# Memory attention: one product over two PSUM banks in place of four, with the reciprocals spread by a zero step

**Profiler page.** One profiled execution on the slowest core, in us unless ns is written; L12 is line 12 of the kernel. 1 busy time (PEld: TensorE's weight loads), 2 busy tenths in 40 slices (PEclk: granted clock), 3 DMA queues, 4 the chain that ended last, 5 costly groups with the idle time before them and its releaser, 6 DMA issues.

```text
span 2655.1 us, 42133 instructions; the slowest of 8 cores (2643.7 to 2655.1 us)
## 1 busy us (share of the span) xinstructions
PE 2510.4 (95%) x14600; PEld 1098.2 (41%) x14600; DVE 1584.2 (60%) x1798; ACT 1366.9 (51%) x1811; POOL 261.2 (10%) x390
## 2 busy tenths in 40 slices
PE   5999999999999999999986999999999999999998
PEld 2444444444333334333323444444444444444443
DVE  6666555555998996999973444444444444444433
ACT  3454457776887875888854332333323233332321
POOL 1000011110000000010110211102021110201120
PEclk9999999999999999999987999999999999999999
DMA  9745264447993002020014324233242423423241
GB/s 200 197 137 151 88 159 93 96 93 181 117 110 44 9 5 44 13 80 18 20 36 163 119 72 151 96 111 119 79 142 70 150 93 111 124 83 112 73 141 64
DMA packets 148027, 263.37 MB, mean 99 GB/s; under 512 B 60128, under 2 KB 101088, under 8 KB 145248
## 3 DMA queue, kind: packets, MB, share of 16 engines
q0 software_dynamic: 37552, 120.09, 19.7%
q1 hardware_dynamic: 110272, 140.59, 18.4%
HBM read 240.18 MB, written 65.54 MB: 115 GB/s over the span
## 4 chain that ended last, share of the span: by engine, by line
PE 80%; DVE 6%; issue 5%; ACT 5%; DMA 3%; SPq 1%; another core or an unknown queue 0%; ACTq 0%; DVEq 0%; POOL 0%; POOLq 0%
PE psum L947 11%; PE psum L924 10%; PE psum L932 9%; PE psum L737 7%; PE psum L602 7%; PE psum L711 6%; PE psum L832 4%; PE psum L716 4%; PE psum L627 3%; PE psum L653 2%; PE psum L855 2%; PE psum L900 2%; DVE arena L1464 2%; PE psum L632 2%; PE psum L598 2%
## 5 line engine op out<-in xcount | busy, mean ns | idle before, releaser
L1464 DVE TENSOR_TENSOR arena<-arena 128x2048 f32<-128x2048 f32 x240 | 555.1, 2313 | 43.6 <-ACT arena L1122 21.5
L1122 ACT ACTIVATE arena<-psum 128x1024 bf16<-128x1024 f32 x512 | 496.4, 1022 | 120.6 <-PE psum L716 107.6
L1220 ACT ACTIVATE arena<-psum 128x512 f32<-128x512 f32 x176 | 105.0, 596 | 473.2 <-PE psum L924 473.0
L924 PE MATMUL psum<-arena 128*128 128x512 bf16 x1408 | 334.8, 381 | 7.3 <-DMA arena<-wu_bf 6.0
L932 PE MATMUL psum<-arena 128*128 128x512 bf16 x1408 | 333.3, 380 | 0.0
L947 PE MATMUL psum<-arena 128*128 128x512 bf16 x1408 | 315.6, 379 | 0.0
L1561 DVE SCALAR_TENSOR_TENSOR arena<-arena,psum 128x512 f32<-128x512 f32 x176 | 120.9, 687 | 323.5 <-ACT arena L1220 321.6
L711 PE MATMUL psum<-arena 128*128 128x512 bf16 x1024 | 267.0, 380 | 16.0 <-ACT arena L1122 13.5
L737 PE MATMUL psum<-arena 128*128 128x512 bf16 x1024 | 266.3, 382 | 11.3 <-ACT arena L1077 10.1
L602 PE MATMUL psum<-arena 128*128 128x512 bf16 x960 | 219.7, 387 | 9.0 <-DVE arena L1331 4.1
L1042 ACT ACTIVATE arena<-psum 128x896 bf16<-128x896 f32 (+2 forms) x192 | 177.7, 930 | 70.6 <-PE psum L632 70.5
(11 more groups left out here) (147 smaller groups left out, 2860.9 us busy)
## 6 DMA issues: line engine op xcount, KB each, us to landing
arena<-wg_bf POOLq DMA_DIRECT2D x176, 256.0 KB, 3.0
arena<-wu_bf POOLq DMA_DIRECT2D x176, 256.0 KB, 3.1
arena<-x SPq DMA_DIRECT2D x64, 512.0 KB, 6.7
out<-arena SPq DMA_DIRECT2D x32, 512.0 KB, 3.0
lat_d<-arena SPq DMA_DIRECT2D x8, 1024.0 KB, 6.7
wg_bf<-w_gate POOLq DMA_DIRECT2D x1, 5632.0 KB, 51.8
wu_bf<-w_up POOLq DMA_DIRECT2D x1, 5632.0 KB, 106.4
wd_bf<-w_down POOLq DMA_DIRECT2D x1, 5632.0 KB, 158.3
```

What stands on the lines that cost most here:

```text
L924: ins = e.matmul(out=ps[j % 2], lhsT=wgu[J % 3][:, 0, c, :], rhs=hgF[:, c, :], start=(c == 0), stop=(c == 7))
L1122: e.activation(out=PT5[G % 3][:, kt % 2, :], in_=psum[:, SLOT_OF[q, kt] % 3 * 1024:SLOT_OF[q, kt] % 3 * 1024 + 1024], func=AF.Exp, scale=S ...
L1464: e.tensor_tensor(out=accD, in0=accD, in1=PT5[G % 3].rearrange("p a b -> p (a b)"), op=ALU.add).then_inc(sem("ad"), 1)
```

**Timings so far.**

- measured time, median (lowest): 2652.76 us (2649.34 us)
- profiled execution, slowest core (span): 2655.1 us
- PE (TensorE) busy: 2510.4 us, 95%
- DVE (VectorE) busy: 1584.2 us, 60%
- ACT (ScalarE) busy: 1366.9 us, 51%
- chain that ended last: PE 80%, DVE 6%, issue 5%, ACT 5%, DMA 3%
- mean granted TensorE clock of the cores: 0.984 to 0.989 of full speed

**Computes.**

```python
SEQ, D_MODEL, N_MEM, M_HEADS, M_HEAD_DIM, D_FF = 4096, 1024, 256, 4, 128, 2816
...
hq = rms_norm(x, norm_mem_q[l])
mk = rms_norm(mem, norm_mem_kv[l])
mq = (hq @ w_mq[l]).reshape(B, S, M_HEADS, M_HEAD_DIM)
mkv = (mk @ w_mkv[l]).reshape(B, M, 2, M_HEADS, M_HEAD_DIM)
mkk, mvv = mkv[:, :, 0], mkv[:, :, 1]
s = jnp.einsum('bshd,bmhd->bhsm', mq, mkk).astype(jnp.float32) * M_HEAD_DIM ** -0.5
p = jax.nn.softmax(s, axis=-1).astype(mvv.dtype)
mo = jnp.einsum('bhsm,bmhd->bshd', p, mvv).reshape(B, S, M_WIDTH)
x = x + mo @ w_mo[l]
...
hf = rms_norm(x, norm_ffn[l])
x = x + (jax.nn.silu(hf @ w_gate[l]) * (hf @ w_up[l])) @ w_down[l]
```

**Patch.** Per token tile, the two reciprocals of two sums each become one of four sums, over both banks. The four products of one head each (`tensor_scalar`, with the reciprocal as a scalar per partition) become one `tensor_tensor` over 2 banks x 2 heads x 128 columns, whose second operand is the four reciprocals read with a zero step over the 128 columns. The semaphore `rco` counts once per tile and not twice. TensorE's and ScalarE's instructions are the same.

```diff
--- before.py
+++ after.py
@@ -1511,20 +1511,15 @@
                 tt = k - 36
                 N = 4 * n + tt
                 e.wait_ge(sem("PV6"), N + 1)
-                for hp in range(2):
-                    src = ps[4 + 2 * (tt % 2) + hp][:, 0:260].rearrange("p (i c) -> p i c", i=2)
-                    rc = small[:, b + 20 + 4 * (tt % 2) + 2 * hp:b + 22 + 4 * (tt % 2) + 2 * hp]
-                    if N >= 2:
-                        e.wait_ge(sem("mo"), N - 1)
-                    e.reciprocal(out=rc.rearrange("p (i c) -> p i c", i=2), in_=src[:, :, 128:129]).then_inc(sem("rco"), 1)
-                for hp in range(2):
-                    src = ps[4 + 2 * (tt % 2) + hp]
-                    e.wait_ge(sem("rco"), 2 * N + hp + 1)
-                    for i in range(2):
-                        c0 = b + 20 + 4 * (tt % 2) + 2 * hp + i
-                        ins = e.tensor_scalar(out=motok[:, tt, (2 * hp + i) * 128:(2 * hp + i + 1) * 128], in0=src[:, i * 130:i * 130 + 128],
-                                              scalar1=small[:, c0:c0 + 1], scalar2=None, op0=ALU.mult)
-                ins.then_inc(sem("mo"), 1)
+                base = 2048 + 1024 * (tt % 2)
+                both = psum[:, base:base + 1024].rearrange("p (h c) -> p h c", h=2)[:, :, 0:260].rearrange("p h (i c) -> p h i c", i=2)
+                rc = small[:, b + 20 + 4 * (tt % 2):b + 24 + 4 * (tt % 2)].rearrange("p (h i c) -> p h i c", h=2, i=2)
+                if N >= 2:
+                    e.wait_ge(sem("mo"), N - 1)
+                e.reciprocal(out=rc, in_=both[:, :, :, 128:129]).then_inc(sem("rco"), 1)
+                e.wait_ge(sem("rco"), N + 1)
+                e.tensor_tensor(out=motok[:, tt, :].rearrange("p (h i c) -> p h i c", h=2, i=2), in0=both[:, :, :, 0:128],
+                                in1=rc.broadcast_to([128, 2, 2, 128]), op=ALU.mult).then_inc(sem("mo"), 1)
             if k in (44, 45, 47, 48):
                 tt = (44, 45, 47, 48).index(k)
                 base = (4, 0, 4, 0)[tt] * 512
```

**Forecast.** TensorE, 95% busy, was taken to bound the kernel where the change acts. Savings of 9.4 us in seven fronts and about 1.7 in the first, sum 11, less 1 given back, gave 2643 us, range 2636 to 2651.

**After the run.** Run time stayed within half a per cent, down by 0.33%.

The changed kernel takes 2645.03 us (median), against 2652.76 us before: 7.7 us less. The ratio is 0.9967, with a 95% interval from 0.9954 to 0.9979, so the gain is 5.6 to 12.2 us of 2652.76. It is faster, clear of noise, and far inside 2%.

The account below looks back on a forecast made before the run.

Parts of the forecast that it names:

- The size of the block's saving: VectorE's work per token tile: from 1.40 us to about 0.91 us, 0.49 us less.
- The price of the product: VectorE's new product of 512 f32 elements with PSUM as a source: 0.69 us, as at L1545.
- that of the reciprocal: VectorE's one reciprocal of 4 elements: 0.18 us, less than the overlapped pair's 0.23 us.
- the gap between them: VectorE, between the new reciprocal and the new product: 0.04 us.
- The path within a front: Seven fronts beside an FFN: third tile's wait of 0.82 us loses 0.49, fourth tile's wait of 1.00 loses about 0.85.
- The sum for a front: Each of seven fronts beside an FFN: 1.34 us less at TensorE's waits, 9.4 us for all seven.
- The unexplained deduction of 0.13 us: First transposes (L886): savings of the third and fourth tiles' blocks both count, yet the wait falls by about 0.85 us.
- The first front: Front without an FFN: blocks run back to back, and about 1.7 us of its three waits go.
- What was given back: TensorE's later waits, such as those for weights: 1 us of the gain is given back.
- The way to the other side: New product's two-bank, zero-step read at half speed: 0.53 us more, block 1.44 us, time about 2654 us; no chance of its own.

**Why the prediction was right, and the step where it was not.**

The prediction said 2643 us, 10 us less, by shortening VectorE's work where TensorE waits for it. Measured were 2645.03 us, 7.7 us less, with an interval of 5.6 to 12.2 us.

Some words for what follows. The part of the kernel that changed runs in eight fronts, one for each block of 512 tokens; seven of them share TensorE with the FFN of the block before, and the first has no FFN beside it. Each front has four token tiles, and VectorE's block is its work on one of them, reciprocals and products. The stretch is the time from a front's first value product to its first transpose on TensorE.

**The cause.** TensorE bounds this part of the kernel, and in each front beside an FFN it waits twice for the normalised heads: with the third tile's value product for the first tile, and with the first transpose for all four. VectorE's block fell from 1.40 to 0.97 us, and the waits for it fell from 15.5 to 6.4 us in all in the profiled core, the first front's included. In each of the seven fronts beside an FFN the stretch fell from 12.58 to 11.33 us, on all cores; 7 x 1.25 = 8.8 us. That the wait and not VectorE's load is what counts was shown by changing the second tile alone, whose products are done well before TensorE asks for them in these fronts: the stretch stayed at 12.58 us, though VectorE was freed of 0.43 us each time, and that time turned up as idle time before VectorE's next product (1.85 us of it and not 1.43).

**Which part of the change brought it.** The product. With one product and two reciprocals the kernel took 2644.23 us against 2655.91 us of the kernel before on the same chip, and the stretch 11.47 us; with one reciprocal and four products it took 2655.81 us, and the stretch 12.62 us. The product gains in two ways, of which the prediction priced the sum and didn't part them: fewer instructions, and a form that costs less for each. From first start to last end the products take:

| | four of 128 elements | one of 512 |
|---|---|---|
| `tensor_scalar` | 1.13 us | 0.75 us |
| `tensor_tensor` | 0.88 us | 0.69 us |

Either step alone brings over half of the 0.44 us, 0.25 for the form and 0.38 for the number, and the second to be made brings the rest. So neither can be given a share of its own: with fewer instructions there are fewer on which the cheaper form saves.

**The size of the block's saving** was forecast as 0.49 us and was 0.43. The price of the product, taken from a residual add of the same size at 0.69 us, and that of the reciprocal, 0.18 us, were right. The term that was mis-sized is the gap between them: 0.04 us was put there, and the product starts 0.28 us after the reciprocal, 0.10 us after its end. That gap was there before as well, with the second reciprocal in it.

**The path within a front** was read rightly: one saving at the third tile's wait (0.82 to 0.40 us), and two at the first transpose (1.00 to 0.17), because the SwiGLU product between the third and the fourth tile's block also starts earlier. The sum for a front came out near, 1.34 us forecast and 1.25 measured, in part by luck. At the third tile's wait 0.49 us were forecast and 0.42 came, which is the gap. At the transpose two savings of 0.49 us would be 0.98, and the prediction put 0.85 there without saying why; measured were 0.83 us, two savings of 0.43 but for 0.03. The unexplained deduction of 0.13 us made up for the gap.

**The first front** was wrong in its mechanism. The prediction let VectorE's four blocks run back to back there, so that all their savings count, and took 1.7 us off TensorE's three waits. The stretch fell by 0.92 us, from 6.73 to 6.75 us on the eight cores to 5.81 or 5.82. Timeline before, on core 7 (the other cores are alike), with the granted clock of the stretch (such a row has PE, PEld, DVE, ACT, POOL, then the granted clock, the DMA share and GB/s):

```profile
1418.50 1.89 PE L876 MATMUL psum<-arena 128*128 128x129 bf16 x16 [1.26 <-ACT arena L1186]
...
1421.18 1.02 PE L876 MATMUL psum<-arena 128*128 128x129 bf16 x8 [0.79 <-DVE arena L1525]
...
1422.38 0.27 DVE L1519 RECIPROCAL arena<-psum 128x2 f32<-128x2 f32 x2
...
1422.49 1.03 PE L876 MATMUL psum<-arena 128*128 128x129 bf16 x8 [0.29 <-DVE arena L1525]
...
1425.24 1.86 PE L886 MATMUL psum<-arena 128*128 128x128 bf16 x16 [1.72 <-DVE arena L1525]
```

```profile
1418.50:1425.24 6.74, 3.94 (x33) 3.23 (x34) 5.33 (x24) 0.00 (x0) 0.00 (x0) 0.50 0.69 235
```

and after, on core 0:

```profile
1417.14 1.89 PE L876 MATMUL psum<-arena 128*128 128x129 bf16 x16 [1.26 <-ACT arena L1186]
...
1419.40 1.91 PE L876 MATMUL psum<-arena 128*128 128x129 bf16 x16 [0.37 <-DVE arena L1521]
...
1420.60 0.18 DVE L1519 RECIPROCAL arena<-psum 128x4 f32<-128x4 f32 x1 [0.46 <-PE psum L876]
1421.24 0.69 DVE L1521 TENSOR_TENSOR arena<-psum,arena 128x512 bf16<-128x512 f32 x1 [0.46 <-DVE arena L1519]
...
1422.96 1.86 PE L886 MATMUL psum<-arena 128*128 128x128 bf16 x16 [1.66 <-DVE arena L1521]
```

```profile
1417.14:1422.96 5.82, 3.80 (x32) 3.22 (x33) 3.31 (x8) 0.00 (x0) 0.00 (x0) 0.50 0.90 351
```

The savings of the first and of the fourth block came through, 0.42 us each. That of the second became idle time of VectorE: the third tile's reciprocals need the third value product, and they start 1.20 us after it began, before and after; VectorE now waits 0.46 us for it. That of the third was nearly lost, as its product starts 0.64 us after the reciprocal and not 0.28, and 0.07 us remain. The three waits fell from 2.80 to 2.03 us.

The clock is not what shortened this stretch. On five of the eight cores of the changed kernel, core 0 among them, it was granted 0.50 throughout, the lower of the two levels (1.2 of 2.4 GHz), as before the change. On the other three it rose within the stretch, and core 7 shows it:

```profile
1420.28 1.51 PE L876 MATMUL psum<-arena 128*128 128x129 bf16 x16 [0.36 <-DVE arena L1521]
...
1423.84 1.18 PE L886 MATMUL psum<-arena 128*128 128x128 bf16 x16 [2.06 <-DVE arena L1521]
```

```profile
1418.02:1423.84 5.82, 3.40 (x33) 2.91 (x34) 3.31 (x8) 0.00 (x0) 0.00 (x0) 0.73 0.80 265
```

There the third and fourth tiles' value products took 1.51 us and not 1.91, and the wait for the last block grew by as much, 2.06 us and not 1.66; the stretch is the same 5.82 us.

To the first transpose of the FFN's norm (L912) it is 24.8 to 28.0 us on the eight cores before and 24.0 to 25.9 after, 1.8 us less in the mean: 0.92 us of that in the stretch, 0.88 behind it. Behind it a core takes either 18.0 to 18.4 us or 19.4 and more. The longer way is found on 6 of 8 cores before and on 1 of 8 after, and over the other kernels on 9 of 16 cores where the blocks that TensorE waits for were left long and on 1 of 32 where they were shortened, not counting one core at 18.9 us. So it goes with the length of the block. The granted clock is 0.76 or less on the longer way and 0.77 to 0.80 on the shorter, and no run kept the clock fixed, so how one leads to the other is open. The forecast of 1.7 us was near the 1.8 us by luck.

**What was given back.** 1 us was allowed for at later waits, those for weights above all. In the mean of the cores these grew by 0.7 us, less than they differ between cores, so this is not shown. From the first value product to the end the cores take 1232.8 us in the mean before and 1222.4 after, 10.4 us less, near the 10 us of the forecast and the 8.8 + 1.8 = 10.6 us of the two parts above. The way to that product, where the kernels are the same, takes 1409 to 1421 us on the eight cores before and 1409 to 1418 us after, a spread as large as the gain. The interval of the measured gain, 5.6 to 12.2 us, holds both 10.4 and 7.7.

**The way to the other side**, a zero step and two banks that halve the speed, did not happen: the product took 692 ns, and a residual add of the same size 691 ns. The Trainium skill (VectorE: DVE Perf Modes, section "The TRN2 errata") gives (N + 151) / 0.96 ns for a `tensor_tensor` add of N f32 elements, as exact at 512 and 2048 elements. By it a product of 512 would take an estimated 691 ns and one of 128 elements 291 ns; the trace agrees at 512 (692 ns) and is a little under it at 128 (284 ns).

**What to carry to other kernels.**

Price a change of an engine that is not the bottleneck by the waits of the bottleneck: name each wait, count how many of the shortened blocks stand in series behind it, and look for the stretches where the saving only becomes idle time. A saving of an engine that also waits for the bottleneck, as in the first front, has to be followed tile by tile: there two of four savings came through. When products are merged, look at the form as well as at the number: here a `tensor_tensor` with a zero step was 0.06 us cheaper than a `tensor_scalar` with a scalar per partition, at 128 and at 512 elements alike. Merging the two reciprocals brought nothing while the first product needed only the first of them.

**What the runs showed of the hardware that was not expected.**

- With a source in PSUM and a bf16 result, `tensor_scalar` with a scalar per partition takes 345 ns at 128 elements and 751 ns at 512, `tensor_tensor` with the same values read by a zero step 284 and 692 ns. Back to back they follow each other every 0.26 us ((1.13 - 0.345) / 3) and every 0.20 us ((0.88 - 0.284) / 3). At about 1.06 ns per element (from 284 to 692 ns over 384 elements) this leaves 0.13 us fixed per instruction for the one and 0.06 us for the other. The Trainium skill (Perfetto Trace Analysis, "Optimizing Scalar/DVE Operations") puts an instruction's overhead with PSUM at about 125 ns; here the first agrees with it and the second is half of it.
- A second reciprocal of 2 elements cost 0.05 us when a single product needed both, and nothing when the products came one by one.
- In the first front, and there alone, the third tile's product starts 0.64 us after its reciprocal on all eight cores of the changed kernel, where it is 0.27 to 0.29 us elsewhere. With one product and two reciprocals, and with two products, the product comes in time, but the third tile's reciprocals start 1.54 to 1.56 us after its value product began and not 1.20. With the second tile changed alone it is that tile's product that starts 0.63 us after its reciprocal. What holds VectorE for these 0.36 us was not tried.
